# The gates of a hybrid attention block: from rows to tokens on the partitions, and head 0's chain placed anew

**Profile.** The page is one execution under the profiler, slowest core; times in us unless marked ns, Lnnn a source line. Parts: engine busy times, 40 slices in busy tenths (PEclk is TensorE's granted clock), DMA queues, the critical chain, the costliest instruction groups (busy, mean ns, idle before and its releaser), DMA issues.

```text
span 1341.4 us, 16418 instructions; the slowest of 8 cores (1326.0 to 1341.4 us)
## 1 busy us (share of the span) xinstructions
PE 1170.2 (87%) x5976; PEld 971.8 (72%) x5976; DVE 841.8 (63%) x2025; ACT 482.6 (36%) x848; POOL 505.9 (38%) x350
## 2 busy tenths in 40 slices
PE   2344679778999999999999999999999999999886
PEld 0133467667888888888888788888878888887664
DVE  5999985695576458555845584249325923591478
ACT  2252554421342324232424232432244324331645
POOL 1557843341224512441254125312531353133335
PEclk9766878887999999999999999999999999998899
DMA  9976660232313531442144214211411231126374
GB/s 270 320 196 198 202 188 17 73 111 87 110 41 115 156 101 47 130 148 93 41 154 146 76 40 134 63 48 58 124 56 55 71 112 55 55 72 191 139 245 162
DMA packets 60464, 157.48 MB, mean 117 GB/s; under 512 B 7240, under 2 KB 7240, under 8 KB 55392
## 3 DMA queue, kind: packets, MB, share of 16 engines
q1 hardware_dynamic: 60384, 156.44, 37.7%
HBM read 155.29 MB, written 1.12 MB: 117 GB/s over the span
## 4 chain that ended last, share of the span: by engine, by line
PE 70%; DVE 15%; DMA 7%; issue 3%; ACT 3%; POOL 1%; SPq 1%; ACTq 0%; DVEq 0%
PE ps L661 47%; DVE acc L1219 5%; PE ps L715 4%; DMA own_raw<-in_w_own 3%; DMA ada<-in_w_mod 3%; PE ps L712 2%; PE ps L769 2%; PE ps L755 1%; PE ps L841 1%; PE ps L765 1%; PE ps L863 1%; PE ps L653 1%; DVE s_valid L1188 1%; PE ps L829 1%; PE ps L639 1%
## 5 line engine op out<-in xcount | busy, mean ns | idle before, releaser
L661 PE MATMUL ps<-h_hi,wr_hi 128*128 128x512 f32 x1008 | 341.5, 420 | 7.8 <-ACT vT L1047 3.6
L567 POOL TENSOR_TENSOR wr_lo<-w_raw,wr_hi 128x512 fp32r<-128x512 f32 x120 | 164.2, 1369 | 432.6 <-ACT wr_hi L920 432.6
L661 PE MATMUL ps<-h_lo,wr_hi 128*128 128x512 f32 x1008 | 317.7, 397 | 0.0
L661 PE MATMUL ps<-h_hi,wr_lo 128*128 128x512 f32 x1008 | 315.3, 394 | 0.0
L572 POOL TENSOR_TENSOR own_lo<-own_raw,own_hi 128x512 fp32r<-128x512 f32 x128 | 170.0, 1334 | 252.3 <-ACT own_hi L928 252.0
L661 PEld LDWEIGHTS ps<-h_hi,wr_lo 128*128 128x128 f32 x1008 | 191.7, 190 | 43.9
L661 PEld LDWEIGHTS ps<-h_lo,wr_hi 128*128 128x128 f32 x1008 | 191.9, 190 | 42.9
L661 PEld LDWEIGHTS ps<-h_hi,wr_hi 128*128 128x128 f32 x1008 | 176.1, 192 | 40.7 <-issue 20.5
L928 ACT ACTIVATE own_hi<-own_raw 128x512 fp32r<-128x512 f32 x128 | 80.8, 632 | 304.7 <-DMA own_raw<-in_w_own 304.4
L1219 DVE SCALAR_TENSOR_TENSOR acc<-ada,cols,acc 128x512 f32<-128x512 f32 x112 | 119.5, 1134 | 1.1 <-DMA ada<-in_w_mod 1.1
L920 ACT ACTIVATE wr_hi<-w_raw 128x512 fp32r<-128x512 f32 x120 | 74.7, 624 | 87.8 <-DMA w_raw<-in_w_main 87.6
(11 more groups left out here) (241 smaller groups left out, 1997.5 us busy)
## 6 DMA issues: line engine op xcount, KB each, us to landing
ada<-in_w_mod SPq DMA_DIRECT2D x32, 1024.0 KB, 9.1
own_raw<-in_w_own SPq DMA_DIRECT2D x128, 256.0 KB, 3.1
w_raw<-in_w_main SPq DMA_DIRECT2D x126, 256.0 KB, 2.7
mixed<-in_w_gate SPq DMA_DIRECT2D x64, 256.0 KB, 3.2
wo_raw<-in_w_out SPq DMA_DIRECT2D x32, 512.0 KB, 5.6
xT<-in_xt SPq DMA_DIRECT2D x4, 2048.0 KB, 25.6
rows_bc<-rows_scratch SPq DMA_DIRECT2D x16, 512.0 KB, 4.5
own_raw<-in_w_main SPq DMA_DIRECT2D x6, 256.0 KB, 11.1
```

Of the source, the lines that this page charges most:

```text
L567: pool.tensor_tensor(wr_lo[:, i % 4, :, :], w_raw[:, i % 4, :, :], wr_hi[:, i % 4, :, :].bitcast(F32), ALU.subtract).then_inc(w_lo, 1)
L661: mm = pe.matmul(half(to, g), w, half(h[:, kt, :], g), start=(kt == 0 and n == 0), stop=(kt == KT - 1 and n == 2))
```

**Timings so far.**

| | before |
|---|---|
| median of 3 runs | 1339.86 us (1337.83 to 1415.25) |
| profiled execution, its own time | 1343.1 us |
| its span, slowest core (all cores) | 1341.4 us (1326.0 to 1341.4) |
| mean granted TensorE clock of the cores | 0.938 to 0.945 |
| TensorE busy | 1170.2 us, 87% |
| VectorE busy | 841.8 us, 63% |
| ScalarE, GpSimd busy | 482.6 us (36%), 505.9 us (38%) |
| chain that ended last | PE 70%, DVE 15%, DMA 7% |

**Computes.**

```python
mod = silu(c) @ w_ada + b_ada
shift, scale, gate = split(mod, 3)
h = rmsnorm(x, norm_g) * (1 + scale) + shift
fq, fk, fv, fz, ff, gq, gk, gv, gz, ga, gb = split_cols(h @ w_in)        # 1024 tokens x 8216
# A) forgetting attention, 8 heads of 128
log_f = log_sigmoid(ff + b_fgate)                                        # 1024 x 8
F = cumsum(log_f)                                                        # over all tokens
fox_o = softmax(q @ k.T * 128**-0.5 + F_i - F_j, causal) @ v * silu(fz)  # q, k: per-head rmsnorm
# B) gated DeltaNet, 8 heads of 128
beta = sigmoid(gb)                                                       # 1024 x 8
g = -exp(A_log) * softplus(ga + dt_bias)                                 # 1024 x 8
gc = cumsum(g)                                                           # within a chunk
gdn_o = rmsnorm(chunk_gated_delta_rule(conv q, k, v; gc, beta)) * silu(gz)
x = x + gate * (concat(fox_o, gdn_o) @ w_out)
return rmsnorm(x, final_g)
```

**Modification.**

- The three gates lie packed in 24 rows, not at rows 0, 32 and 64. ScalarE adds the bias and sets the sign as before; TensorE then turns them at head 0's slot 0 into `gate_in`, tokens on the partitions and 24 columns a block, 192 in all.
- The elementwise steps run on those 192 columns, at slot 4 on VectorE. 1/(1+e) comes from `reciprocal` instead of an exponential of minus the logarithm on ScalarE.
- At slot 5 TensorE makes the cumulative sums within a block by matmuls with an upper triangle of ones: once with tokens on the partitions, into `gcol`, and once in rows for the transfers. VectorE adds what the blocks before give.
- The rows are stored at slot 7 (before: 15).
- Head 0's delta steps start at slot 12 (before: 16), and step 18 stands at slot 28 (before: 26). Steps 24 to 35 stand in slots 33 to 40, some of them two to a slot, and head 0's `fox` steps of slots 27 to 30 come 4 slots later. From slot 41 on all is as before. Heads 1 to 7 are unchanged.

```diff
+        gate_in = mC[:, 0:GATES * NB]
+        gate_log = kdec[:, 0:64 * NB].rearrange("p (j c) -> p j c", j=NB)
...
-            return {16: (0, 1, 2, 3), 18: (17, 4, 5, 6), 19: range(7, 15), 25: (15,), 26: (18, 19), 27: (20, 21),
-                    28: (22, 23)}.get(slot, (slot - 5,) if slot > 28 else ())
+            return {12: (0, 1, 2, 3), 13: (17, 4, 5, 6), 14: range(7, 15), 23: (15,), 28: (18,), 29: (19,), 30: (20,),
+                    31: (21,), 32: (22, 23), 33: (24,), 34: (25, 26), 35: (27,), 36: (28, 29), 37: (30,),
+                    38: (31, 32), 39: (33,), 40: (34, 35)}.get(slot, (slot - 5,) if slot > 40 else ())
+
+        def k_late(m):
...
-        GATES_ROWS = 2 + 7 + 4 + NB
-        GATES_SLOT = 14
+        GATES_DVE, GATES_ACT = 2 + 6 + 2 + 5, 5
+        GATES_TURN, GATES_SUM, GATES_STORE = 0, 5, 7
...
-                if m == 0 and slot == 15:
-                    sp.wait_ge(gates_dve, GATES_ROWS)
+                if m == 0 and slot == GATES_STORE:
+                    sp.wait_ge(gates_dve, GATES_DVE)
...
                     if m == 0:
                         pe.wait_ge(gates_cols, 2)
+                        pe.wait_ge(gates_dve, GATES_DVE)
+                        pe.wait_ge(gates_act, GATES_ACT)
...
                         own_step(m, slot - 17)
-                    if m == 0 and slot == GATES_SLOT:
+                    if m == 0 and slot == GATES_TURN:
                         pe.wait_ge(consts, CONSTS)
-                        pe.wait_ge(gates_dve, GATES_ROWS)
+                        pe.wait_ge(gates_act, 1)
                         for j in range(NB):
-                            mm = pe.transpose(blk(mAB, j)[:, 0:96], blk(g_u[0:96, :], j), ident[0:96, 0:96])
+                            mm = pe.transpose(gate_in[:, j * GATES:(j + 1) * GATES], blk(g_u[0:GATES, :], j),
+                                              ident[0:GATES, 0:GATES])
+                        mm.then_inc(gates_turned, 1)
+                    if m == 0 and slot == GATES_SUM:
+                        pe.wait_ge(dve_consts, 8)
+                        pe.wait_ge(gates_dve, 2 + 6 + 2)
+                        pe.matmul(mD[:, 0:H * NB], upto[:, :], gate_log[:, :, 32:32 + H], start=True, stop=True)
+                        for j in range(NB):
+                            mm = pe.matmul(blk(mAB, j)[0:32 + H, :], gate_log[:, j, 0:32 + H], upto[:, :],
+                                           start=True, stop=True)
                         mm.then_inc(gates_turned, 1)
...
                 act.activation(t, t, ACT.Silu).then_inc(conv_silu, 1)
 
-            def gates_rows():
-
-                rows = slice(0, 96)
+            def gates_first():
+
+                rows = slice(0, GATES)
                 act.wait_ge(begin_used, BEGIN - 1)
                 act.wait_ge(gates_dve, 2)
                 act.activation(g_u[rows, :], mAB[rows, :], ACT.Identity, bias=gatecol[rows, 1:2],
                                scale=gatecol[rows, 0:1]).then_inc(gates_act, 1)
-                act.activation(gatecol[rows, 2:3], gatecol[rows, 2:3], ACT.Exp).then_inc(gates_act, 1)
-                act.wait_ge(gates_act, 1)
-                act.activation(g_nt[rows, :], g_u[rows, :], ACT.Abs).then_inc(gates_act, 1)
+
+            def gates_logs():
+
+                act.activation(a_exp, a_exp, ACT.Exp).then_inc(gates_act, 1)
+                act.wait_ge(gates_turned, 1)
+                act.activation(gate_part(0), gate_in, ACT.Abs).then_inc(gates_act, 1)
                 act.wait_ge(gates_act, 3)
-                act.activation(g_nt[rows, :], g_nt[rows, :], ACT.Exp, scale=-1.0).then_inc(gates_act, 1)
-
+                act.activation(gate_part(0), gate_part(0), ACT.Exp, scale=-1.0).then_inc(gates_act, 1)
                 act.preload_act_table_set("natural_log")
                 act.wait_ge(gates_dve, 3)
-                act.activation(kdec[rows, :], gv[rows, :], ACT.Ln).then_inc(gates_act, 1)
-                act.wait_ge(gates_act, 5)
-                act.wait_ge(gates_dve, 4)
-                act.activation(gv[rows, :], kdec[rows, :], ACT.Exp, scale=-1.0).then_inc(gates_act, 1)
+                act.activation(gate_part(2), gate_part(1), ACT.Ln).then_inc(gates_log, 1)
 
             def beta_cols():
 
-                act.wait_ge(gates_turned, 1)
-                act.activation(gcol[:, :, NB:2 * NB], blocks(mAB)[:, :, 64:64 + H].rearrange("p j h -> p h j"),
-                               ACT.Exp, scale=-1.0).then_inc(gates_cols, 1)
+                act.wait_ge(gates_dve, 2 + 6)
+                act.activation(gcol[:, :, NB:2 * NB].rearrange("p h j -> p j h"), gate_kind(3, 2), ACT.Exp, scale=-1.0).then_inc(gates_cols, 1)
+
+            def decay_rows():
+                act.wait_ge(gates_turned, 2)
+                act.activation(g_u[32:32 + H, :], mAB[32:32 + H, :], ACT.Copy).then_inc(gates_act, 1)
 
             def delta(m, s):
...
 
             take_conv(0, 0)
+            gates_first()
             take_conv(0, 1)
-            gates_rows()
+            gates_logs()
...
                     if slot == (7 if m else 4):
                         silu_conv(m, 1)
                         log_exp_tables()
+                    if m == 0 and slot == GATES_SUM:
+                        beta_cols()
+                        decay_rows()
                     if m < H - 1:
...
+            dve.tensor_scalar(upto[:, :], causal_t[:, :], 0.0, None, ALU.is_ge).then_inc(dve_consts, 1)
...
-                r, e, w, ln = g_u[rows, :], g_nt[rows, :], gv[rows, :], kdec[rows, :]
+            def gates():
+
+                e, w, ln, r = (gate_part(i) for i in range(4))
+                inverse = e
...
                 step(dve.tensor_scalar(w, e, 1.0, None, ALU.add))
-                step(dve.scalar_tensor_tensor(out=e, in0=w, scalar=-1.0, in1=e, op0=ALU.add, op1=ALU.subtract))
-
-                dve.wait_ge(gates_act, 6)
-                step(dve.scalar_tensor_tensor(out=e, in0=e, scalar=-1.0, in1=w, op0=ALU.mult, op1=ALU.mult))
-                step(dve.tensor_tensor(ln, ln, e, ALU.add))
-                step(dve.scalar_tensor_tensor(out=r, in0=r, scalar=0.0, in1=ln, op0=ALU.max, op1=ALU.add))
-                step(dve.scalar_tensor_tensor(out=gatecol[rows, 3:4], in0=gatecol[rows, 2:3], scalar=-1.0,
-                                              in1=gatecol[rows, 0:1], op0=ALU.mult, op1=ALU.mult))
-                step(dve.tensor_scalar(r, r, gatecol[rows, 3:4], None, ALU.mult))
-
-                fox_rows = blocks(g_u[0:H, :])
-                step(dve.tensor_tensor(fox_rows, fox_rows, valid_sb[0:H, :].unsqueeze(2).to_broadcast([H, NB, P]),
-                                       ALU.mult))
-                step(dve.tensor_tensor_scan(g_u[0:H, :], ones[0:H, 0:1].to_broadcast([H, SEQ]), g_u[0:H, :], 0.0,
-                                            ALU.mult, ALU.add))
-                step(dve.tensor_scalar(ksum[0:H, :], valid_sb[0:H, :], -1.0, BIG, ALU.add, ALU.mult))
-                step(dve.tensor_tensor(fox_rows, fox_rows, ksum[0:H, :].unsqueeze(2).to_broadcast([H, NB, P]),
+                step(dve.scalar_tensor_tensor(out=r, in0=w, scalar=-1.0, in1=e, op0=ALU.add, op1=ALU.subtract))
+                step(dve.reciprocal(inverse, w))
+
+                step(dve.scalar_tensor_tensor(out=r, in0=r, scalar=-1.0, in1=inverse, op0=ALU.mult, op1=ALU.mult))
+                dve.wait_ge(gates_log, 1)
+                step(dve.tensor_tensor(ln, ln, r, ALU.add))
+                step(dve.scalar_tensor_tensor(out=r, in0=gate_in, scalar=0.0, in1=ln, op0=ALU.max, op1=ALU.add))
+                assert done[0] == 2 + 6
+
+                dve.memset(kdec[:, 0:64 * NB], 0.0).then_inc(gates_zero, 1)
+                dve.wait_ge(gates_zero, 1)
+                dve.tensor_tensor(gate_log[:, :, 0:H], gate_kind(3, 0),
+                                  valid_sb[:, :].unsqueeze(2).to_broadcast([P, NB, H]), ALU.mult).then_inc(gates_dve, 1)
+                step(dve.scalar_tensor_tensor(out=gate_log[:, :, 32:32 + H], in0=gate_kind(3, 1), scalar=-1.0,
+                                              in1=a_exp.unsqueeze(1).to_broadcast([P, NB, H]), op0=ALU.mult,
+                                              op1=ALU.mult))
+
+            def gates_sums():
+
+                dve.wait_ge(gates_turned, 2)
+                dve.tensor_copy(gcol[:, :, 0:NB], mD[:, 0:H * NB].rearrange("p (j h) -> p h j", j=NB))\
+                    .then_inc(gates_cols, 1)
+                done = [2 + 6 + 2]
+
+                def step(ins):
+                    ins.then_inc(gates_dve, 1)
+                    done[0] += 1
+                    dve.wait_ge(gates_dve, done[0])
+
+                fox_sums = blocks(mAB[0:H, :])
+                totals, begins = krstd[0:H, :], ksum[0:H, :]
+                step(dve.tensor_copy(brstd[0:H, :], fox_sums[:, :, P - 1]))
+                step(dve.tensor_tensor_scan(totals, ones[0:H, 0:1].to_broadcast([H, NB]), brstd[0:H, :], 0.0, ALU.mult,
```

(78 more changed lines are left out.)

**After the run.** New time over old: 0.9943, so faster.

| | before | after |
|---|---|---|
| median | 1341.74 us (8 runs) | 1333.09 us (8 runs, 1329.22 to 1336.64) |
| ratio | | 0.9943 [0.9928, 0.9959] |
| profiled execution, its own time | 1343.1 us | 1331.76 us |
| its span, slowest core | 1341.4 us | 1330.0 us |
| mean of the 8 cores' spans | 1332.7 us | 1324.0 us |

The kernel is 0.57% faster, 7.6 us of 1341.74 (0.41 to 0.72%). About 19 us had been forecast. In some executions the cores of one die show a lower granted clock and the time is longer (as in the one of 1415.25 us before); each ratio leaves them out and compares with runs of the kernel before taken along with it, so it isn't the ratio of the two medians.

The account below looks back on a forecast made before the run. TensorE was taken to bound the kernel almost everywhere, except at head 0's start, where it waits for VectorE. Gains of 18.4 us waits plus 8.3 us clock, less 7.5 us, gave about 19 us: 1321 us, range 1309 to 1335.

Parts of the forecast that it names:

- About 19 us: Whole kernel: 18.4 us of waits and 8.3 us of clock gained, 7.5 us given back.
- the band: Whole kernel: within 2% of the time before, chance 0.77; faster by over 2% 0.2, slower by over 2% 0.03.
- The bottleneck: Start of head 0: TensorE waits on VectorE, 7.9 us for gates at slot 14, 10.5 us for base inverses at slot 26.
- 240 forecast: Head 0's gate rows: the store can leave near 240 us, 15 to 16 us earlier than at 255.6 us.
- 246 forecast: Head 0's chain: TensorE reaches slot 12 near 246 us, so the chain placed there isn't starved for long.
- just done: Head 0, slot 28: the base solve should be just done, so both large waits nearly vanish.
- Nothing after head 0 gave time back: Behind head 0: nothing later works on less or more and TensorE is full, so the gain stays.
- the terms given back: Head 0: cumulative sums about 2.5 us, kdec wait 1 us more, paired scan steps about 4 us; 7.5 us together.
- 18.4 + 8.3 us: Start of head 0: 18.4 us from the two large waits, 8.3 us from the lowered clock behind them.
- 1 us more for kdec: Slot 13: TensorE there near 252 us, kdec ready near 255 us; wait 3 to 4 us, 1 us more than before.
- 4 us for the scan steps that share a slot: Head 0's scan: TensorE must wait for VectorE inside paired steps, about 4 us given back.
- 2.5 us for the sums: Cumulative sums of the gates on TensorE: nine small matmuls, about 2.5 us given back.

**Why the gain was 7.6 us and not 19.**

The change turned the gates to tokens and started head 0's chain at slot 12 instead of 16. The prediction said 1321 us (1309 to 1335), within 2% most likely. The kernel took 0.9943 [0.9928, 0.9959] of the time before, 1333.09 us at the median. The direction and the band were right, and the size was less than half of what the sum said.

**What held.** The bottleneck was named rightly: TensorE stood 7.9 us for the gates and 10.5 us for the base solve of head 0 (VectorE's inversion of the 32x32 blocks), both behind VectorE. Of the first 1.7 us are left, at another place; of the second nothing on the slowest core, and 1.1 us at most on the others. The rows of the gates are stored at 240.5 us (240 forecast, 255.6 before), and TensorE comes to slot 12 at 246.1 us (246 forecast). By slot 28, where TensorE needs the base solve for the inversion, it was to be just done: it ends 70.9 us after head 0's first matmul and TensorE comes at 72.3 us (means of the 8 cores), and on five cores the two fall together. Nothing after head 0 gave time back: 7.1 us were gained when head 1 begins, 8.7 us in the mean span.

**What failed: the terms given back.** By the prediction the waits and the lost clock would give 18.4 + 8.3 us. Against that it set 5 us of new waits (1 us more for kdec, the scaled keys, and 4 us for the scan steps that share a slot) and 2.5 us for the sums, and no clock at all behind the waits that stay or come. On the slowest cores TensorE's waits between 200 and 345 us shrank from 28.3 to 20.8 us, 7.5 us instead of 13.4. The time lost to a lowered clock, busy time times (1 - granted clock) in slices of 5 us, shrank from 13.5 to 10.1 us, 3.4 us instead of 8.3. With 2.2 us for the sums that leaves 8.7 us; at the attention's scores of head 0 the 8-core mean shows 8.9. As the mean of the 8 cores the waits within head 0 shrank from 26.6 to 17.1 us, 9.5 us less, and the lost clock from 11.8 to 9.7 us, only 2.1 less. So both terms were too large, and by that mean the clock's was the further off.

The waits that weren't in the sum are these. For kdec TensorE stood 6.0 us where 3.7 had been reckoned, as kdec came 17 us behind the store and not 15. It stood 1.7 us for the gates at slot 5, which wasn't seen. And it stood 7.0 us for the low parts of the own weights (those that project the core's own tokens), 2.7 us before (8-core means: 6.6 and 3.8 us); the prediction has no term for these.

**The main cause** is a late load that the large wait had hidden, and the clock behind it. The queue that issues the transfers works in program order. At head 0's slot 25 it had a load of a gate piece (weights of the adaLN gate, not of the three gates that were turned) that may only start when VectorE has used the piece before, and VectorE does that behind the whole base solve, at 298 us. Behind it in the queue stood the own weights: the queue stood for 5.5 us, and issued them 0.4 us after that load. Before the change the queue stood in the same way, for 10.8 us until 305.2 us, but TensorE was waiting for the base solve itself until 307.8 us, and had no such wait after it. With the solve off TensorE's path the own weights became the next thing to wait for: 2.7 us at 305.5 us (2.1 to 4.6 us on the 8 cores), and then 10 us at 0.67 and 0.50 of the clock. Moving head 0's gate pieces four slots later, and nothing else, took the kernel from 0.9943 to 0.9884 [0.9847, 0.9921] of the time before, 1327.33 us; that is about 8 of the 11 us that were missing. The stretch from the inversion to the attention's key-norm sums fell from 27.1 to 20.5 us.

What came back was clock, and not waiting. As the mean of the 8 cores TensorE then stood 4.7 us less for own weights and 4.9 us more for the base solve at the inversion, so that its waits were 17.3 us in all, and 17.1 without the move; the time lost to the clock fell from 9.7 to 5.5 us. The gate pieces weren't moved in the kernel before, nor with the old slots. That the move would gain nothing there is read from the trace of before alone.

**A wait taken away ahead of the inversion came back at it.** With the steps that need kdec three slots later and the gate pieces as they were, the wait for kdec fell from 6.0 to 2.2 us, 4.1 us came up at the inversion, and the kernel took 0.9926 [0.9901, 0.9950]. On top of the moved gate pieces the same edit gave nothing measurable: 0.9857 [0.9802, 0.9912] against 0.9884, head 1 reached 145.3 us after head 0's first matmul instead of 144.6, and one wait of 11.1 us at the inversion. The new slots of head 0's chain earned nothing by themselves either: with the new gates and the old slots the kernel took 0.9945 [0.9922, 0.9967], with a wait of 10.2 us at the inversion.

**What sets the end of the base solve** is VectorE, and GpSimd with it. A pair of solve operations of 0.3 us takes 1.4 us when one of GpSimd's splits of 1.3 us begins beside it. A split is the subtraction that makes the low part of a weight piece. The sooner the weights come, the more splits fall into the solve: it took 36.2 us before with 10 or 11 of them beside it, 38.1 us after with 13 or 14, and 41.2 us with the gate pieces moved and 14 to 18. With the own weights' splits of head 0 cut from 512 to 32 columns on top of the moved gate pieces (the low part of that product is left out, and TensorE uses the high part twice) it took 28.8 us, and the kernel 1322.57 us, 0.9804 [0.9732, 0.9876] of the time before. The Trainium skill, "SBUF — State Buffer", section "Who interferes with whom", states that a VectorE instruction with two SBUF inputs contends with a GpSimd instruction that reads SBUF, and that the port pair which the two share is an exclusive lock. The trace agrees: both are such instructions, and the VectorE pair lasts as long as the split beside it, 1.38 against 1.30 us.

**The clock.** It dropped to 0.55 and 0.77 behind the wait of 6.0 us, to 0.62 and 0.69 behind 2.9 us, and to 0.67 and 0.50 behind 2.7 us. Together these dips cost 10.1 us. In the kernel before, 9.0 us were lost behind the two large waits, close to the 8.3 us forecast, and 4.4 us more behind small waits between 270 and 290 us. So the prediction sized the clock behind the two waits that it removed, and gave that behind the new ones none. How long a wait is doesn't tell what clock it costs: with the gate pieces moved, the steps that need kdec three slots later raised the wait at the inversion from 5.0 to 10.2 us (8-core means), and the lost clock went from 5.5 to 5.0 us. The Trainium skill, "TensorE: Matmul & The Clock Gate", section "What's actually happening", says that the throttled state is the default and activity releases it. The rows agree: the granted clock falls to between 0.50 and 0.77 behind these waits, and is back at 1.00 while TensorE goes on busy.

**Smaller terms.** The scan steps that now share a slot were reckoned at 4 us. Waits of 2.8 us show, and from the attention's scores to head 1's key after needs 35.0 us, before 33.2. ScalarE has three table loads of 1.28 us in the chain behind slot 33. But putting the attention's key norm ahead of the Silu to save two of them, on top of the moved gate pieces and the later steps for kdec, took the kernel from 0.9857 to 0.9942 [0.9913, 0.9971]: TensorE then waited 4.7 us at a scan step.

**Left open.** How the 9.4 us that the short splits won by the start of head 1 divide between a shorter solve and earlier own weights was not measured; TensorE's waits for own weights fell by 0.8 us of them (8-core means, 1.9 to 1.1), and the wait at the inversion by 5.0 us. Why the clock dips behind one small wait and not behind another is open too. Nor were the new slots tried with the gate pieces moved and the scan unpaired.

**What to carry to other kernels.**

When a large wait of the main engine is about to go, list what else is late in that stretch but hidden under it, above all loads that stand in an in-order queue behind a wait for the same slow engine. Their cost is zero before and real after. Price the clock behind every wait that stays or comes, from rows of all cores, and expect that an engine fed better puts more work of its helpers beside the one on the critical path.

**What wasn't expected of the hardware.**

- GpSimd's 128x512 subtraction of 1.3 us holds up VectorE operations of 0.1 to 0.2 us each for its whole length: 116 of them took 29.9 us beside 17 such splits, and 19.5 us beside 4 of them and 10 short ones.
- In the changed kernel a wait of 2.7 us was followed by two slices of 5 us at a granted 0.67 and 0.50.
- The broadcast of 512 KB to 128 partitions took 5.1 us in after, 4.5 us before, for the same rows.
